# Four of the mixing stage's u and gate units made between the B and C units, decay sums by one product, and the first u and gate in the scan's last step

### What does this kernel compute?

```python
proj = h @ w_in                                     # z, xbc, dt_raw, u, g_ssd, g_pool
z, xbc, dt_raw, u, g_ssd, g_pool = split(proj)
xbc = silu(depthwise_causal_conv(concat(conv0, xbc)))   # x heads, B groups, C groups
dt = softplus(dt_raw + dt_bias)
y, new_ssm = ssd_scan(xs, dt, -exp(a_log), B, C, ssm0)  # needs cumulated decays per chunk and sequence
y = rmsnorm((y + d_skip * xs) * silu(z)) * ssd_norm
ssd_out = y @ w_ssd_branch
pooled = trailing_means(concat(pool0, u)) - u           # windows 2, 4, 8, 16
pool_out = ((pooled @ pool_w) * pool_scale) @ w_pool_branch
merged = sigmoid(g_ssd) * ssd_out + sigmoid(g_pool) * pool_out
return merged @ w_out
```

### Which lines change?

Tiles 2 and 5 of "mix" have their u and gate units made early: three between the B and C units, one ahead of the scan in place of 22 of the 26 filler products. ScalarE copies each from PSUM to SBUF. The eight per-sequence decay sums become one product over a masked copy made by VectorE. In the scan's last step the first u unit stands after the sample-state products; the first gate unit follows that step. The mix loops are unrolled, and the order of the weight transfers follows.

```diff
+EARLY = (2, 5)
+def early_at(i):
+    return U0["bc"] + (4, 6, 8, 12)[i]
+EARLY_AFTER, EARLY_BANK = (2, 3, 5), (2, 3, 1)
 # ScalarE
+            def evict_early(L, i, bank):
+                act.wait_ge(e_full, L * N_EARLY + i + 1)
+                act.activation(early[i], bank[:, 0:T], ACT.Copy).then_inc(e_done, 1)
...
-                else:
-                    evict_ys(L, t)
-                ahead(L, "ssd", z_at(q, last), 2 * t - 2 * q)
+                evict_ys(L, t)
+                ahead(L, "ssd", N_EARLY + z_at(q, last), 2 * t - 2 * q)
...
                     silu_xbc(L, c, bc[:, c, :], (1 + c) % RING)
+                    if c in EARLY_AFTER:
+                        i = EARLY_AFTER.index(c)
+                        evict_early(L, i, kb[EARLY_BANK[i]])
+                        split_at(L, U0["dt"] + 6 + c + i)
...
                 exp_l(L, 0, 0)
+                evict_early(L, 3, gb[Z_BANK])
+                split_at(L, U0["dt"] + 15)
 # VectorE
+                    dve.drain()
+                    dve.tensor_tensor(own_a[:, :, :], rep(a4[0:SAMPLE, 0, 0, :], SEQS, 1), rep(con[0:SAMPLE, C_BLK:C_BLK + SEQS], N_HEADS, 2),
+                                      ALU.mult).then_inc(a4_done, 1)
 # TensorE: the scan's last step
                 ins.then_inc(ys_full, 1)
+                if last:
+                    mix_unit(L, 0, 0)
 # TensorE: between the B and C units
                         ins.then_inc(dt_full, 1)
+                        early_unit(L, 0, kb[EARLY_BANK[0]])
+                    elif c == N_GROUPS:
+                        early_unit(L, 1, kb[EARLY_BANK[1]])
                 b_token_major(0)
+                pe.wait_ge(e_done, L * N_EARLY + 1)
+                early_unit(L, 2, kb[EARLY_BANK[2]])
                 from_bc(N_GROUPS + 2)
+                pe.wait_ge(e_done, L * N_EARLY + 2)
...
-                for b in range(SEQS):
-                    ins = pe.matmul(kb[3][:, 2 * DK + b * N_HEADS:2 * DK + (b + 1) * N_HEADS], con[0:SAMPLE, C_BLK + b:C_BLK + b + 1].broadcast_to([SAMPLE, P]),
-                                    a4[0:SAMPLE, 0, 0, :], start=True, stop=True)
-                ins.then_inc(cum_full, 1)
+                pe.matmul(kb[3][:, 2 * DK:2 * DK + SEQS * N_HEADS], cc(C_ONE, P, SAMPLE), own_a[:, :, :].rearrange("p b h -> p (b h)"),
+                          start=True, stop=True).then_inc(cum_full, 1)
+                pe.wait_ge(e_done, L * N_EARLY + 3)
                 b_token_major(1)
...
                 pe.wait_ge(cb_free, L * N_GROUPS + 1)
-                fill(10)
+                pe.wait_ge(xbc_done, L * NXBC + 2 * N_GROUPS + 1)
+                early_unit(L, 3, gb[Z_BANK])
                 b_times_c(3)
-                fill(16)
+                fill(4)
 # TensorE: mix
-                mix(0, True)
-                with pe.Fori(1, KD) as k:
-                    mix(k, False)
+                for k in range(KD):
+                    at, m = mix_at(k), mix_bank_at(k)
+                    if k not in EARLY:
+                        for n in range(2):
+                            if k + n:
+                                mix_unit(L, k, n)
+                        at, m = at + 2, m + 2
+                    if k == 0:
+                        pe.wait_ge(b_done, L * N_B + KF + KI)
+                        mean(L, ST_Y)
+                    evicted(L, M0["mix"] - 1 if k == 0 else mix_bank_at(k) - 1)
+                    for n in range(2):
+                        unit(L, at + n, (at + n) % RING, SB_BANK, bhi, blo, UT * n, n == 0, n == 1)
+                        if k == n == 0:
+                            spread(L, ST_Y)
```

More of the change, by code:

```diff
@@ L78 @@
 STORES = KI // 4 + 1
-N_G = 2 * (2 * KF + KD) + 1 + 2 * N_GROUPS + 2 * KI + 3 * KD + KD + 2 * KD + KD
+EARLY = (2, 5)
+N_EARLY = 2 * len(EARLY)
+N_G = 2 * (2 * KF + KD) + 1 + 2 * N_GROUPS + 2 * KI + 3 * KD - N_EARLY + KD + 2 * KD + KD
 N_A = 3 * KD
@@ L113 @@
     "f1i": (2 * KF, 2 * KF), "f1o": (OUT_UNITS * KD, KD), "dt": (1, 1), "bc": (2 * N_GROUPS, 2 * N_GROUPS),
-    "ssd": (2 * KI, 2 * KI), "mix": (4 * KD, 3 * KD), "pw": (len(PW_UNITS), KD),
+    "ssd": (2 * KI, 2 * KI), "mix": (4 * KD, 3 * KD - N_EARLY), "pw": (len(PW_UNITS), KD),
     "pbr": (2 * KD, 2 * KD), "wo": (KD, KD), "f2i": (2 * KF, 2 * KF), "f2o": (OUT_UNITS * KD, KD),
@@ L132, in slot_of, with bc_at, mix_at, mix_bank_at @@
     return (U0[phase] + n) % RING
+def early_at(i):
+    return U0["bc"] + (4, 6, 8, 12)[i]
+EARLY_AFTER, EARLY_BANK = (2, 3, 5), (2, 3, 1)
+def bc_at(c):
+    return U0["bc"] + c + min(max(c - N_GROUPS + 1, 0), N_EARLY - 1)
+def mix_at(k):
+    return U0["mix"] + N_EARLY + 4 * k - 2 * sum(e < k for e in EARLY)
+def mix_bank_at(k):
+    return M0["mix"] + 3 * k - 2 * sum(e < k for e in EARLY)
+def stored_at(u):
+    for i in range(N_EARLY):
+        if u == early_at(i):
+            return U0["mix"] + 4 * EARLY[i // 2] + i % 2
+    for c in range(2 * N_GROUPS):
+        if u == bc_at(c):
+            return U0["bc"] + c
+    if u == U0["ssd"] + N_EARLY - 1:
+        return U0["ssd"]
+    if U0["ssd"] + N_EARLY < u < U0["mix"] + N_EARLY:
+        return u - N_EARLY
+    for k in range(KD):
+        if mix_at(k) <= u < mix_at(k + 1):
+            return U0["mix"] + 4 * k + u - mix_at(k) + (2 if k in EARLY else 0)
+    return u
 def z_bank(last):
@@ L224, in build @@
         eab = sb("eab", [P, 2, T])
+        early_rows = sb("early_rows", [P, N_EARLY, T])
+        early = [early_rows[:, i, :] for i in range(N_EARLY)]
         class Carve:
@@ L256, in build @@
         lx = c.take(2, T)
+        own_a = c.take(SEQS, N_HEADS, rows=SAMPLE)
         xs = t_b[:, 2:4, :]
@@ L355, in build @@
         s_out = sem("y_stored")
+        e_full = sem("early_unit_full")
+        e_done = sem("early_unit_evicted")
+        e_gate = sem("early_gate_scaled")
         def cc(c, n=P, rows=P):
@@ L371, in _, with unit, units, apart @@
         def _(sp_):
-            def unit(u, slot):
+            def unit(u, slot, back=0):
                 sp_.wait_ge(w_rawfree, u + 1)
-                sp_.dma_start(wraw[:, slot, :], wts[u, :, :]).then_inc(w_landed[slot], 16)
-            def units(L, u0, u1):
+                sp_.dma_start(wraw[:, slot, :], wts[u - back, :, :]).then_inc(w_landed[slot], 16)
+            def units(L, u0, u1, back=0):
                 with sp_.Fori(u0 // RING, u1 // RING) as i:
                     for s in range(RING):
-                        unit(L * UNITS + RING * i + s, s)
+                        unit(L * UNITS + RING * i + s, s, back)
+            def apart(L, u0, u1):
+                for u in range(u0, u1):
+                    unit(L * UNITS + u, u % RING, u - stored_at(u))
             for L in range(DEPTH):
@@ L384, in _ @@
                 sp_.dma_start(cst[:, :, :], cst_in[L, :, :, :]).then_inc(s_hist, 16)
-                units(L, U0["f1o"], UNITS)
+                scan = -(-(U0["ssd"] + N_EARLY) // RING) * RING
+                mixed = mix_at(1) // RING * RING
+                past = -(-mix_at(KD) // RING) * RING
+                units(L, U0["f1o"], U0["dt"])
+                apart(L, U0["dt"], scan)
+                units(L, scan, mixed, N_EARLY)
+                apart(L, mixed, past)
+                units(L, past, UNITS)
             for s in range(AHEAD):
@@ L434, in ssd_step @@
             def ssd_step(L, t, q, last):
-                u = U0["ssd"] + 2 * t
+                u = U0["ssd"] + N_EARLY + 2 * t
                 if not last:
@@ L444, in ssd_step @@
                                    st[:, :].rearrange("p (b h d) -> p b h d", b=SEQS, h=2), rep(ds_, HEAD_DIM, 3), ALU.mult).then_inc(st_dec, 1)
-                lo(L * UNITS + U0["ssd"] + z_at(t, last) + AHEAD, slot_of("ssd", z_at(q + 2, last) + AHEAD))
+                lo(L * UNITS + U0["ssd"] + N_EARLY + z_at(t, last) + AHEAD, slot_of("ssd", z_at(q + 2, last) + AHEAD))
             for s in range(AHEAD):
@@ L456, in _ @@
                 sum_x(L, U0["dt"], 1, S_X1)
-                run(L, U0["dt"] + 2, U0["ssd"] + 1)
+                run(L, U0["dt"] + 2, U0["ssd"] + N_EARLY + 1)
                 for g in range(N_GROUPS):
@@ L464, in _ @@
                     ssd_step(L, KI - TILES_PER_GROUP + j, j % 2, j == TILES_PER_GROUP - 1)
-                run(L, U0["mix"], U0["f2i"])
+                run(L, U0["mix"] + N_EARLY, U0["f2i"])
                 sum_x(L, U0["f2i"], 2, S_X2)
@@ L491, in ahead, with split_at @@
                 split(u, slot)
+            def split_at(L, u):
+                act.wait_ge(w_landed[u % RING], L * (UNITS // RING * 16) + u // RING * 16 + 16)
+                split(L * UNITS + u, u % RING)
+            def evict_early(L, i, bank):
+                act.wait_ge(e_full, L * N_EARLY + i + 1)
+                act.activation(early[i], bank[:, 0:T], ACT.Copy).then_inc(e_done, 1)
             def root(L, n):
@@ L626, in ssd_step @@
                 if not last:
-                    ahead(L, "ssd", 1 + 2 * q, 2 * t - 2 * q)
```

(95 more changed lines are left out.)

### Where does the old version spend its time?

The page is one execution under the profiler, slowest core; times in us unless marked ns, Lnnn a source line. Parts: engine busy times, 40 slices in busy tenths (PEclk is TensorE's granted clock), DMA queues, the critical chain, the costliest instruction groups (busy, mean ns, idle before and its releaser), DMA issues.

```text
span 1996.4 us, 39920 instructions
## 1 busy us (share of the span) xinstructions
PE 1960.8 (98%) x13684; PEld 1911.9 (96%) x13684; DVE 928.1 (46%) x1840; ACT 965.4 (48%) x1714; POOL 1244.4 (62%) x564
## 2 busy tenths in 40 slices
PE   8999999999999999999999999999999999999998
PEld 8999999999899999999999999899999999999997
DVE  4222047888646426221052210678885462364422
ACT  4334357777533444343354333677774334444432
POOL 5666764555566666667766677545555666666675
PEclk9999999999999999999999999999999999999999
DMA  4444433555544443444434444335555444434453
GB/s 172 147 137 153 158 117 110 175 168 173 163 153 148 140 147 111 142 137 157 154 113 144 147 154 158 103 113 175 173 176 164 142 142 147 154 110 147 147 166 113
DMA packets 87707, 292.08 MB, mean 146 GB/s; under 512 B 16336, under 2 KB 17488, under 8 KB 87632
## 3 DMA queue, kind: packets, MB, share of 16 engines
q1 hardware_dynamic: 68544, 249.13, 37.4%
q10 hardware_dynamic: 19088, 41.97, 6.0%
HBM read 269.11 MB, written 21.95 MB: 146 GB/s over the span
## 4 chain that ended last, share of the span: by engine, by line
PE 87%; DVE 5%; ACT 3%; issue 1%; DVEq 1%; DMA 1%; POOL 1%; ACTq 0%; SPq 0%; POOLq 0%
PE gb L1198 23%; PE gb L1202 23%; PE gb L1201 23%; PE gb L1214 2%; PE gb L1217 2%; PE gb L1221 2%; PE kb L1423 2%; DVE alo L833 2%; ACT ahi L516 1%; PE kb L1387 1%; PE kb L1380 1%; DVE x L855 1%; PE kb L1412 1%; POOL wlo L397 1%; PE kb L1405 1%
## 5 line engine op out<-in xcount | busy, mean ns | idle before, releaser
L397 POOL TENSOR_TENSOR wlo<-wraw,whi 128x1024 fp32r<-128x1024 f32 x474 | 1140.5, 2406 | 662.3 <-ACT whi L483 626.2
L1198 PE MATMUL gb<-ahi,whi 128*128 128x336 f32 (+1 forms) x1920 | 615.1, 320 | 5.1 <-ACT bc L583 3.7
L1202 PE MATMUL gb<-ahi,wlo 128*128 128x336 f32 (+1 forms) x1920 | 609.2, 317 | 0.0
L1201 PE MATMUL gb<-alo,whi 128*128 128x336 f32 (+1 forms) x1920 | 608.6, 317 | 0.0
L483 ACT ACTIVATE whi<-wraw 128x1024 fp32r<-128x1024 f32 x469 | 490.0, 1053 | 203.9 <-PE gb L1198 146.2
L1198 PE MATMUL gb<-bhi,whi 128*128 128x336 f32 (+1 forms) x1240 | 391.1, 315 | 1.1 <-DVE blo L1149 0.7
L1201 PE MATMUL gb<-blo,whi 128*128 128x336 f32 (+1 forms) x1240 | 388.9, 314 | 0.0
L1202 PE MATMUL gb<-bhi,wlo 128*128 128x336 f32 (+1 forms) x1240 | 388.9, 314 | 0.0
L1198 PEld LDWEIGHTS gb<-ahi,whi 128*128 128x128 f32 x1920 | 364.3, 190 | 9.3 <-ACT bc L583 5.3
L1201 PEld LDWEIGHTS gb<-alo,whi 128*128 128x128 f32 x1920 | 364.6, 190 | 0.0
L1202 PEld LDWEIGHTS gb<-ahi,wlo 128*128 128x128 f32 x1920 | 363.1, 189 | 0.0
(11 more groups left out here) (210 smaller groups left out, 2358.2 us busy)
## 6 DMA issues: line engine op xcount, KB each, us to landing
wraw<-wts SPq DMA_DIRECT2D x474, 512.0 KB, 3.2
ssm_o<-tail ACTq DMA_DIRECT2D x32, 576.0 KB, 4.1
st<-ssm_in ACTq DMA_DIRECT2D x32, 512.0 KB, 3.3
x<-x_in ACTq DMA_DIRECT2D x2, 672.0 KB, 5.2
pool_o<-tail ACTq DMA_DIRECT2D x2, 540.0 KB, 4.6
y<-fo ACTq DMA_DIRECT2D x4, 256.0 KB, 2.2
tail<-pst_in ACTq DMA_DIRECT2D x2, 480.0 KB, 6.2
cst<-cst_in SPq DMA_DIRECT2D x2, 288.0 KB, 3.7
```

The source lines that it names most:

```text
L397: pool.tensor_tensor(wlo[:, s, :], wraw[:, s, :], whi[:, s, :].bitcast(F32), ALU.subtract).then_inc(w_lo, 1)
L1198: ins = pe.matmul(gb[bank][:, 0:n], whi[:, slot, w], xh, start=first and j == 0, stop=False)
L1201: pe.matmul(gb[bank][:, 0:n], whi[:, slot, w], xl, start=False, stop=False)
L1202: ins = pe.matmul(gb[bank][:, 0:n], wlo[:, slot, w], xh, start=False, stop=last and j == tiles - 1)
```

### How fast was the old version?

| What | Value |
|---|---|
| Median of 3 runs | 1997.44 us (1995.58 to 1997.53) |
| The profiled execution: its time, its span | 1998.15 us, 1996.4 us |
| TensorE, VectorE, ScalarE, GpSimd busy | 98%, 46%, 48%, 62% |
| Chain that ended last: TensorE's share | 87% |
| One unit, start to next product (456.61 to 460.41 us) | 3.8 us |
| High part of one unit on ScalarE (L483) | 1053 ns, x469 |
| Low part of one unit on GpSimd (L397) | 2406 ns, x474 |
| Idle TensorE ahead of a B or C unit, first layer (L1198, released by ScalarE's bc) | 1.08 us at 297.56, 0.57 us at 302.43 |
| Filler products (L1484) | 52 in two layers, in runs of 10 and 16: 1.44 and 2.16 us |

### What was expected?

TensorE, busy 98% of the span, was taken to bound the kernel. Per layer 2.3 + 3.2 + 1.4 + 1.6 + 1.5 - 1.6 - 1.2 = 7.2 us, 14 us in all, gave 1983 us (range 1972 to 1993).

### What happened to the run time?

About level: a run takes 0.3% more time than it did.

The changed kernel takes 2003.26 us (median of 8 runs, 1999.75 to 2005.22) against 1997.49 us before (median of 8 runs). The ratio is 1.003, with a 95% interval of 1.0021 to 1.0039: slower by 0.3%, about 6 us. The profiled execution has a span of 2003.4 us, against 1996.4 us before.

A forecast was written before the change was run, and what follows sets the result against it.

The forecast's parts named there:

- the term for the fourth early unit: Ahead of the scan: replacing 22 fillers gives 3.0 us, delaying the last B by C product costs some; counted 1.5 us.
- The last step's idle time and dip: Scan's last step: 2.3 us of TensorE idle time and 3.2 us from its half clock, both nearly gone per layer.
- The decay sums: Eight sums per sequence become one product: 1.4 us saved at full clock, dip avoided every second time, 1.6 us, per layer.
- The SSD products of tiles 2 and 5: Run straight after the previous tile's in one PSUM bank; TensorE waits for VectorE's eviction, 0.8 us twice, 1.6 us lost.
- The waits of the early units among B and C: Between B and C units, ScalarE is full, so early units wait 1.2 us per layer beyond the idle time filled.
- The strongest way to end slower: Both dips stay, three early units among B and C wait 3.5 us each: about 2011 us; chance of slower 0.07.

### Why was the prediction wrong?

It forecast 1983 us (1972 to 1993), and the kernel took 2003.26 us. The step that failed is the term for the fourth early unit, "I count 1.5 us": that unit was to replace 3.0 us of filler products and to cost 1.5 us by delaying the last B by C product, its eviction and the first x tile. This followed the unit through TensorE and ScalarE's evictions and left out GpSimd. The delay that it did count was there: the fourth unit waited 0.45 us and the first x tile's products 1.06 us, 1.5 us in the first layer. What it left out cost about 6 us in each layer, by the 12.0 us that one reordering gave back in the two.

- **The main cause of the measured outcome** is that GpSimd's causal masks, the B by C products times the causal pattern, came late. With the fourth early unit, ScalarE's split (the making of the high part) of the scan's first z unit stood behind the first exponentials. GpSimd makes that unit's low part ahead of the masks, so it stood 17.78 and 19.88 us in the two layers. VectorE's first masked products wait for the masks and TensorE for those products: 4.11 us idle in each layer. Behind it lay 6.9 us at half clock in the first layer and 3.4 us in the second. With only the masks put ahead of that low part the changed kernel took 1991.27 us, 12.0 us less, and with only the split put late the kernel before took 2010.84 us, 13 us more. The Trainium skill, page "PSUM — Partial Sum Buffer", section "Engine vs sequencer instructions", says of ScalarE, VectorE and GpSimd that their queues are strict first in, first out. The trace agrees: no mask ran in those 17.78 us.
- **A second cause of the same kind, almost as large**, was also absent from the forecast. With the first u unit made earlier, the norm of y was wanted before the pooling history had landed, and VectorE's reciprocal for that norm stood behind the history's copy. TensorE waited 1.66 and 3.40 us; in the first layer the copy itself was slow too, 2.43 us beside a low part on GpSimd against 0.22 us in the second layer. With only the reciprocal put first the changed kernel took 1992.4 us, 10.9 us less. With both moves it took 1981.33 us, so each of the two causes alone was enough to take away most of what the change won.
- **The last step's idle time and dip** (a dip is a stretch at half clock) were forecast as nearly gone, 5.5 us per layer. The idle time at the two waits named did go. The dip shrank to 3.4 us of half clock in the first layer, after a new wait of 2.00 us for the gate unit's low part, which stands on GpSimd behind the product with the sample states. In the second layer a dip of 6.9 us stood a little later, behind the norm's wait of 3.40 us. This term was right as a mechanism and too large in this kernel.
- **The decay sums**, one product in place of eight, were forecast to save 1.4 us at full clock. They take 0.70 us instead of 3.52 us, of which all but about 0.2 us ran at half clock (granted clock 0.73 over 308 to 312 us, 0.50 over 312 to 316 us). By an estimate from these figures that is about 1.8 us at full clock, so about 1.1 us was saved. The dip at that place, forecast as avoided every second time, was gone in the first layer and there in the second. Over the four profiles of kernels with one product it stands in 3 of 8 layers, over the two with eight products in 4 of 4.
- **The SSD products of tiles 2 and 5**, which follow the previous tile's in the same PSUM bank, were forecast to wait 0.8 us for VectorE's eviction, twice per layer. The wait measured 0.60 us, four times in all.
- **The waits of the early units among B and C** were forecast at 1.2 us per layer beyond the idle time filled. The first layer shows 0.99 and 1.33 us where before 1.08 and 0.57 us stood: 0.7 us more.
- **The strongest way to end slower** named these same waits, grown to a full split of 3.5 us each, with both dips staying. The kernel did end slower, but not in that way: none of these waits passed 1.33 us.

With the two orders mended the kernel took 1981.33 us, near the 1983 us forecast. The sums behind it agree: the forecast's terms for both layers make 18.4 us less busy time of TensorE (9.6 for the dips, 2.8 for the sums, 6.0 for the fillers). They make 4.0 us more idle time (3.0 for the fourth unit's delay, 3.2 for the shared bank, 2.4 for the early units' waits, less 4.6 in the last steps). The profiles have 19.6 us less and 3.6 us more. Single terms do not all agree. In the two mixers the half clock fell from 27.3 to 3.4 us, worth about 12 us where 9.6 us were forecast, and in the first layer the last step kept a wait of 2.03 us that was to be gone. So the miss came from the terms left out; that the mended kernel lands so close is in part errors that cancel.

### What carries over to other kernels?

Moving work for one engine also moves the instructions that feed it on the helpers, and each helper here worked through its program in order. So for every instruction that becomes later, list what stands behind it on its own engine and who waits for that; for every result that is wanted sooner, list what stands ahead of it. Here two such reorderings, of a few lines, turned 6 us lost into 16 us won. A short wait can cost nearly its own length again: behind the first layer's 4.11 us of idle TensorE lay 6.9 us at half clock, a loss of some 3.4 us more.

### What did the runs show of the hardware?

A VectorE instruction that reads two operands from SBUF can be held for as long as a GpSimd instruction runs. In the changed kernel's timeline of VectorE the same addition (L1069, acc and sq) took:

```profile
538.59 0.50 DVE L1069 TENSOR_TENSOR acc<-acc,sq 128x336 f32<-128x336 f32 x1
...
549.65 2.63 DVE L1069 TENSOR_TENSOR acc<-acc,sq 128x336 f32<-128x336 f32 x1 [0.39 <-ACT sq L717]
```

At 538.59 us GpSimd ran nothing; at 549.65 us it was making a low part:

```profile
549.55 2.37 POOL L457 TENSOR_TENSOR wlo<-wraw,whi 128x1024 fp32r<-128x1024 f32 x1 [0.33 <-POOL wlo L457]
```

It ended at 551.92 us, the addition at 552.28 us. That addition feeds the norm of y, but here its delay cost TensorE nothing: TensorE was in the gate unit until it took the sum at 554.48 us. The Trainium skill, page "SBUF — State Buffer", section "SBUF: two separate sides", says that VectorE and GpSimd share a port pair held by one of them for a whole instruction, and that a VectorE instruction with two SBUF inputs takes part in this against a GpSimd instruction that reads SBUF. The rows agree: 2.63 us beside the low part, 0.50 us without it.

The clock's fall was not bound to one place. At the decay sums the changed kernel kept full clock in one layer and lost it in the other, with the same instructions. The first layer's wait for the gate unit's low part came with 3.4 us at half clock in the changed kernel (2.00 us of waiting) and with none when both orders were mended (2.03 us). Over the whole span of the profiled executions, 2 x (1 - granted clock) x length, summed over stretches, gives 41.5 us at half clock before, 41.5 us after the change and 11.4 us with both moves; 5 to 7 us of each lie behind TensorE's last product, where they cost nothing. The change by itself thus moved the half clock to other places and did not shorten it.
